# Blocks of chunk 1 between the blocks of chunk 0 in the first feed-forward of a hybrid decoder layer

## The chip, the cores and the metric

The kernel runs on all 8 cores of one Trainium2 chip, each core on 128 of the 1024 tokens and, for what needs neighbours, on the 128 before them. All cores run the same program and don't talk to each other. The metric is the device time of one execution in microseconds, that of the slowest core.

## The reference

```python
def swiglu_ffn(h, w_gu, w_down):
    gate, up = jnp.split(h @ w_gu, 2, axis=-1)
    return (jax.nn.silu(gate) * up) @ w_down

x = x + 0.5 * swiglu_ffn(rms_norm(x, ffn1_norm), ffn1_w_gu, ffn1_w_down)
h = rms_norm(x, mix_norm)
q, k, v, c_pre, b_post, u, g_attn, g_conv = split_cols(h @ w_in, IN_WIDTHS)
...
x = x + merged @ w_out                     # sliding-window attention and short convolution, gated
x = x + memory_cross_attention(rms_norm(x, xattn_norm), rms_norm(mem, mem_norm), wq, wkv, wo)
x = x + 0.5 * swiglu_ffn(rms_norm(x, ffn2_norm), ffn2_w_gu, ffn2_w_down)
return rms_norm(x, final_norm)
```

The width is 1024, the feed-forward's inner width 2816, everything is float32. Only the beginning of the first feed-forward matters here.

## The kernel before

All weights are one stream of blocks of 128 x 1024 float32 (512 KB), in the order of `stream()`. Every matmul is made from three: each operand is split into a high part (ScalarE's copy to the reduced float32, line 868) and a low part (VectorE's difference, line 1144), and `three` (lines 481 to 483) multiplies high by high, high by low and low by high. A block passes through a ring of 8 raw slots (`raw`), then of 6 slots of split blocks (`wsp`).

The feed-forward goes over 11 chunks of 256 inner columns. A chunk has four blocks of gate and up weights (`gu`), each with two of the eight slices of the contraction, and two blocks of down weights. In the first feed-forward a core has two tiles of tokens, so each `gu` block is 12 matmuls of 512 columns. The step `("gu", 0, c)` ends when its four blocks are multiplied; then ScalarE makes silu of the gate (line 932), VectorE multiplies it by the up half (line 1305, `act`), TensorE turns the product (`turn_act`, line 550) and later multiplies it by the down weights.

The first four blocks come in another form. x turned (`xT`) is needed with them: so the host packs slice kt of xT, 256 columns, with the half block that is multiplied by it, 512 columns, into one transfer of 384 KB; there are eight of these (line 385). ScalarE and VectorE split both parts of each (lines 905 to 909 and 1191 to 1196). Only the scale of the norm needs x itself (1 MB, line 390): it is squared on ScalarE (line 913) and VectorE (line 1221), the root is taken (line 917), and silu scales by its reciprocal.

The order of every engine is written out by hand. TensorE takes the four blocks of chunk 0, the four of chunk 1, `turn_act(0)`, and the four of chunk 2. On ScalarE and VectorE, `keep(upto)` emits the splits of all blocks below `upto` that aren't emitted yet, ahead of whatever follows; `after(end)` keeps up to `end + 5` (ScalarE) or `end + 4` (VectorE) and then waits until `end` blocks have been multiplied. `FIRST` and `END` of a step are its first block and the block count after which it is done. The DMA queue of SP issues the eight slices, then blocks 4 to 7, x, and blocks 8 to 11; from the next one on, each waits for the low part of the block eight places earlier in the ring. In the second feed-forward, chunk 0 and chunk 1 already stand interleaved a little (`OPENING`, and the order in `gate_up`).

Of the kernel before, what the change touches and what calls it, by code (L numbers as in the profile page):

```python
# [14 lines left out]
P = 128  # L15
D, S, F, M = 1024, 1024, 2816, 256
HALF = 512
DT, MT = D // P, M // P
# [61 lines left out]
for _step, _n in stream():  # L80
    FIRST[_step] = BLOCKS
    BLOCKS += _n
    END[_step] = BLOCKS
OPENING = ((0, 1, 3, 4), (2, 5, 6, 7))
END[("gu", 1, 0)] += 1

HALVED = 4
SLICE = 2 * P + HALF  # L90


# [25 lines left out]
AHEAD_PAIRS = [FIRST[("down", 1, c)] // 2 for c in (1, 4, 7)] + [  # L118
    FIRST[("gu", 1, 0)] // 2 + 1, FIRST[("gu", 1, 1)] // 2 + 1] + [FIRST[("down", 1, c)] // 2 for c in (0, 2, 3)]
AHEAD_AT = [FIRST[("mv", 0)] + n for n in (10, 14, 16)]  # L120
RING = [n for n in range(HALVED, BLOCKS) if n // 2 not in AHEAD_PAIRS]


def block_at(step, b):

    if step in (("gu", 1, 0), ("gu", 1, 1)):
        return FIRST[("gu", 1, 0)] + OPENING[step[2]][b]
    return FIRST[step] + b


# [7 lines left out]
def hs(h):  # L138
    return slice(h * HALF, (h + 1) * HALF)
# [6 lines left out]
def build(nc, x, mem, memT, weights, consts, places, final_gain, out):  # L146
    with ExitStack() as ctx:
# [144 lines left out]
        def early(kt):  # L292
            return first[:, kt, 0:2 * P]

        def early_half(n, k):
            return first[:, 2 * n + k, 2 * P:SLICE]

        def laid(n, count):

            at = DT * P * SLICE + (n - HALVED) * P * BLOCK  # L300
            return weights[at:at + count * P * BLOCK].rearrange("(a p n) -> p a n", a=count, p=P)

        def lows(n):
            return low_made, SPLIT_NO[n] + 1
# [61 lines left out]
        @block.sync  # L366
        def _(sp):
            def fetch(k):

                if k >= RAW:  # L370
                    n = RING[k - RAW]
                    if n in WHOLE:
                        sp.wait_ge(block_done, n + 1)
                    else:
                        sp.wait_ge(*lows(n))
                sp.dma_start(raw[:, k % RAW:k % RAW + 1, :], laid(RING[k], 1)).then_inc(raw_in[k % RAW], 16)

            def fetch_ahead(k):
                sp.wait_ge(block_done, END[("mk", 5)])
                n = 2 * AHEAD_PAIRS[k]  # L380
                sp.dma_start(ahead[:, 2 * k:2 * k + 2, :], laid(n, 2)
                             ).then_inc(ahead_in[k], 16)

            for kt in range(DT):
                sp.dma_start(first[:, kt, :], weights[kt * P * SLICE:(kt + 1) * P * SLICE].rearrange("(p n) -> p n", p=P)  # L385
                             ).then_inc(first_in[kt], 16)
            for k, n in enumerate(RING):
                fetch(k)
                if n == RAW - 1:
                    sp.dma_start(xs[:, :, :], x).then_inc(x_in, 16)  # L390
                if n in AHEAD_AT:
                    fetch_ahead(AHEAD_AT.index(n))
            sp.wait_ge(scaled_out[0], 1)
            sp.dma_start(out[:, hs(0)], result[:, hs(0)]).then_inc(out_done, 16)
            sp.wait_ge(out_done, 32)
# [82 lines left out]
        def _(pe):  # L478
# [12 lines left out]
            def rows(step, blocks, outs, tokens, source, norm=None, in_the_middle=None):  # L491

                for b in blocks:
                    n = block_at(step, b)
                    if n >= HALVED:
                        pe.wait_ge(*lows(n))
                    for k in range(2):
                        kt = 2 * b + k
                        if n < HALVED:
                            pe.wait_ge(*((half_low, n + 1), lows(n))[k])  # L500
                        if norm is not None:
                            pe.wait_ge(h_low, channel(norm, kt))
                        for o, cols in zip(outs, tokens):
                            ins = three(o, both(source, kt, cols), parts(n, k * HALF, (k + 1) * HALF),
                                        kt == 0, kt == DT - 1)
                        if k == 0 and in_the_middle:
                            in_the_middle()
                    ins.then_inc(block_done, 1)
# [17 lines left out]
            def gate_up(f, c, in_second_block):  # L526
                tiles = tiles_of(f)
                if f == 0 and c >= 2:
                    pe.wait_ge(act_made, per_tile(f, c - 1 - (c == 2), 1))
                if f == 1 and c >= 2:  # L530
                    pe.wait_ge(act_made, per_tile(f, c - 2, 0))
                order = [(c, b) for b in range(4)]
                if f == 1 and c < 2:
                    order = ([(0, 0), (0, 1), (1, 0), (0, 2), (0, 3)], [(1, 1), (1, 2), (1, 3)])[c]
                for d, b in order:
                    rows(("gu", f, d), (b,), [gu_bank(f, d, i) for i in range(len(tiles))],
                         [tok(t) for t in tiles], hT, norm=3 * f if d == 0 else None,
                         in_the_middle=in_second_block if (d, b) == (0, 1) else None)
# [317 lines left out]
        def _(e):  # L856
# [19 lines left out]
            def high(norm, kt, source):  # L876
                e.activation(hT[:, 0, kt, tok_cols(norm)], source, ACT.Copy, scale=gn[:, norm, kt:kt + 1]
                             ).then_inc(h_high, 1)
# [23 lines left out]
            e.wait_ge(made_consts, 2)  # L902
            e.activation(junk[:, 0:1], ones[:, 0:1], ACT.Copy)
            e.wait_ge(const_in, 16)
            for kt in range(2 * HALVED):
                n, k = divmod(kt, 2)
                e.wait_ge(first_in[kt], 16)
                high(0, kt, early(kt))
                e.activation(wsp[:, n, 0, hs(k)], early_half(n, k), ACT.Copy).then_inc((half_high, high_made)[k], 1)
            emitted = HALVED  # L910
            keep(RAW)
            e.wait_ge(x_in, 16)
            e.activation(junk[:, :], xs[:, 1, :], ACT.Square, accum_out=ss[:, 1:2]).then_inc(squared, 1)
# [220 lines left out]
        def _(e):  # L1134
# [53 lines left out]
                keep(END[("mk", j)] + SPLIT - 2)  # L1188

            e.memset(epst[:, :], EPS).then_inc(eps_made, 1)  # L1190
            for kt in range(2 * HALVED):
                n, k = divmod(kt, 2)
                low(0, kt, early(kt))
                e.wait_ge((half_high, high_made)[k], n + 1)
                e.tensor_tensor(wsp[:, n, 1, hs(k)], early_half(n, k), wsp[:, n, 0, hs(k)].bitcast(F32), ALU.subtract
                                ).then_inc((half_low, low_made)[k], 1)
            emitted = HALVED
            keep(SPLIT)

            steps = 0  # L1200
# [311 lines left out]

def weight_blocks(w):
    made = np.concatenate(list(blocks_in_steps(w)), 0)
    at = FIRST[("gu", 1, 0)]
    opening = made[at:at + 8].copy()
    for c in range(2):
        for b in range(4):
            made[at + OPENING[c][b]] = opening[4 * c + b]
    return made  # L1520


# [39 lines left out]
def launch_arrays(x, mem, positions, rel_bias, ffn1_norm, mix_norm, sinks, conv_w, xattn_norm, mem_norm, ffn2_norm,  # L1562
                  final_norm, **w):

    def channels(a):

        return a.reshape(a.shape[0], DT, P).transpose(2, 1, 0)

    def tokens(a):
        return a.reshape(-1, P, D).transpose(1, 0, 2)  # L1570

    blocks = weight_blocks(w)
    gains = np.stack([g.reshape(DT, P).T for g in (ffn1_norm[0], mix_norm[0], xattn_norm[0], ffn2_norm[0], mem_norm[0])], 1)
    table = np.zeros((4, BUCKETS, 4, HEADS), rel_bias.dtype)
    for g in range(4):
        table[g, :, g] = rel_bias
    limits = np.array([[STARTS[b], (STARTS + [WINDOW])[b + 1]] for b in range(BUCKETS)], np.float32)
    same = {
        "mem": tokens(mem[0]), "memT": channels(mem[0]),
        "final_gain": np.tile(final_norm.reshape(1, D), (P, 1)),  # L1580
        "consts": np.concatenate([gains.reshape(P, -1), table.reshape(P, -1), np.tile(limits, (4, 1)),
                                  channels(conv_w[0]).reshape(P, -1), np.tile(sinks.reshape(1, -1), (P, 1))], 1),
    }
    xp = np.concatenate([np.zeros((P, D), x.dtype), x[0]], 0)
    pp = np.concatenate([np.full(P, POS_PAD, positions.dtype), positions[0]], 0)
    for c in range(CORES):
        near = xp[c * P:(c + 2) * P]
        pos_q, pos_k = pp[(c + 1) * P:(c + 2) * P], pp[c * P:(c + 2) * P]
        places = np.concatenate([np.tile(pos_q, (P, 1)), np.tile(pos_k, (P, 1)), pos_q.reshape(P, 1),
                                 pos_k.reshape(2, P).T], 1)  # L1590
        xT = channels(near)
        slices = [np.concatenate([xT[:, kt, :], blocks[kt // 2, :, hs(kt % 2)]], 1) for kt in range(DT)]
        stream_of = np.concatenate([np.concatenate([a.reshape(-1) for a in slices]), blocks[HALVED:].reshape(-1)])
        yield {"x": tokens(near), **same, "weights": stream_of, "places": places}


# [15 lines left out]
```

## Time and profile before

| | us |
|---|---|
| median of 3 runs | 500.46 |
| the three runs | 499.73, 500.46, 544.3 |
| the profiled execution | 498.88 |
| its span (core 0, the slowest) | 497.1 |
| spans of all cores | 495.6 to 497.1 |
| TensorE busy | 484.9 (98%) |
| VectorE busy | 362.0 (73%) |
| ScalarE busy | 315.0 (63%) |
| GpSimd busy | 40.0 (8%) |

The span runs from the first to the last instruction of the core. Of the 12.2 us in which TensorE is not busy, some 6.5 lie behind its last matmul, and most of the others in the first 22 us. L481 in a row is line 481; PE is TensorE, PEld its weight loads, ACT ScalarE, DVE VectorE, SP the engine that issues most of the DMAs. A matmul's duration in the rows reaches into the next one's; the distance from start to start is what it costs.

### The profile page before, as it was taken

The numbers are of one execution on the slowest core, as the hardware profiler recorded it, in microseconds if no ns is written. First come the engines' busy times: TensorE is split into PE (matmuls) and PEld (weight loads), VectorE is DVE, ScalarE is ACT, GpSimd is POOL, SyncE is SP. The second block draws the span as 40 slices with busy tenths as digits, with TensorE's granted clock in tenths as the row PEclk, the third lists the DMA queues.
The fourth block names the chain that finished last, engine by engine and source line by source line (L and its number), as shares of the span: only waits on it lengthen the run. The fifth ranks groups of instructions, "written<-read, shape, count | busy, mean of one in ns | idle before, by whom it ended". The sixth has DMA issues, their size and how long they took to land.

```text
span 497.1 us, 8256 instructions; the slowest of 8 cores (495.6 to 497.1 us)
## 1 busy us (share of the span) xinstructions
PE 484.9 (98%) x2552; PEld 411.4 (83%) x2552; DVE 362.0 (73%) x463; ACT 315.0 (63%) x452; POOL 40.0 (8%) x72
## 2 busy tenths in 40 slices
PE   7899999999999999999999999999999999999994
PEld 6688888888888888988999888988888878888883
DVE  4679575876978677664335978985843979998983
ACT  5585444437535444574348898768764799888873
POOL 1003210111010000011121001200001000000001
PEclk9999999999999999999999999999999999999998
DMA  7997997745855767549587998999999999998951
GB/s 229 331 336 229 285 316 249 239 125 192 225 161 197 219 184 212 157 133 285 171 255 213 308 330 289 275 341 319 278 326 343 333 318 328 282 277 265 328 186 43
DMA packets 34874, 125.66 MB, mean 253 GB/s; under 512 B 4176, under 2 KB 4304, under 8 KB 34448
## 3 DMA queue, kind: packets, MB, share of 16 engines
q1 hardware_dynamic: 31632, 114.57, 72.5%
q0 software_dynamic: 2912, 10.23, 7.9%
q8 instruction: 22, 0.36, 0.3%
q10 hardware_dynamic: 288, 0.34, 0.2%
q14 instruction: 20, 0.16, 0.1%
HBM read 124.53 MB, written 0.59 MB: 252 GB/s over the span
## 4 chain that ended last, share of the span: by engine, by line
PE 92%; DMA 3%; ACT 2%; DVE 1%; SPq 1%; issue 1%; ACTq 0%; DVEq 0%
PE bank L481 26%; PE bank L483 26%; PE bank L482 26%; PE bank L522 6%; DMA raw<-in_weights 3%; PE bank L550 2%; PE bank L711 1%; PE bank L587 1%; ACT wsp L868 1%; PE bank L697 1%; SPq L385 1%; PE bank L605 1%; PE bank L686 1%; PE bank L816 1%; PE bank L797 1%
## 5 line engine op out<-in xcount | busy, mean ns | idle before, releaser
L868 ACT ACTIVATE wsp<-raw 128x1024 fp32r<-128x1024 f32 x188 | 196.1, 1059 | 94.1 <-PE bank L483 78.1
L1144 DVE TENSOR_TENSOR wsp<-raw,wsp 128x1024 fp32r<-128x1024 f32 x188 | 221.9, 1225 | 14.4 <-ACT wsp L868 13.2
L481 PE MATMUL bank<-wsp,hT 128*128 128x512 f32 x376 | 148.9, 396 | 3.9 <-DVE wsp L1144 2.3
L483 PE MATMUL bank<-wsp,hT 128*128 128x512 f32 x376 | 146.8, 390 | 0.0
L482 PE MATMUL bank<-wsp,hT 128*128 128x512 f32 x376 | 146.4, 389 | 0.0
L481 PEld LDWEIGHTS bank<-wsp,hT 128*128 128x128 f32 x376 | 70.6, 188 | 20.2 <-issue 6.5
L483 PEld LDWEIGHTS bank<-wsp,hT 128*128 128x128 f32 x376 | 70.6, 188 | 15.1
L482 PEld LDWEIGHTS bank<-wsp,hT 128*128 128x128 f32 x376 | 70.7, 188 | 13.8
L481 PE MATMUL bank<-wsp,actT 128*128 128x512 f32 x132 | 53.2, 403 | 0.0
L483 PE MATMUL bank<-wsp,actT 128*128 128x512 f32 x132 | 51.6, 391 | 0.0
L482 PE MATMUL bank<-wsp,actT 128*128 128x512 f32 x132 | 51.5, 390 | 0.0
L522 PE MATMUL bank<-hF,raw 128*128 128x130 f32 x256 | 30.0, 275 | 0.0
L483 PEld LDWEIGHTS bank<-wsp,actT 128*128 128x128 f32 x132 | 24.8, 188 | 5.5
L522 PEld LDWEIGHTS bank<-hF,raw 128*128 128x128 f32 x256 | 29.2, 190 | 0.1
L1305 DVE SCALAR_TENSOR_TENSOR act<-bank,rstd,sil 128x256 f32<-128x256 f32 x33 | 15.0, 481 | 19.1 <-ACT sil L932 18.7
L482 PEld LDWEIGHTS bank<-wsp,actT 128*128 128x128 f32 x132 | 24.9, 188 | 4.7
L481 PEld LDWEIGHTS bank<-wsp,actT 128*128 128x128 f32 x132 | 24.8, 188 | 4.6
L932 ACT ACTIVATE sil<-bank,rstd 128x256 f32<-128x256 f32 x33 | 14.4, 471 | 15.6 <-PE bank L483 15.6
L402 POOL DMA_DIRECT2D rep<-rel_dram x32 | 15.8, 501 | 83.1 <-DVE hot L1257 78.1
L1257 DVE SCALAR_TENSOR_TENSOR hot<-rep,held,inrange 128x1024 fp32r<-128x1024 bf16 x8 | 10.3, 1284 | 13.8 <-PE bank L587 13.7
L481 PE MATMUL bank<-memhT,wsp 128*128 128x256 f32 x64 | 18.5, 289 | 0.0
L483 PE MATMUL bank<-memhT,wsp 128*128 128x256 f32 x64 | 18.1, 283 | 0.0
(186 smaller groups left out, 529.3 us busy)
## 6 DMA issues: line engine op xcount, KB each, us to landing
raw<-in_weights SPq DMA_DIRECT2D x204, 512.0 KB, 7.5
begin<-in_weights SPq DMA_DIRECT2D x8, 384.0 KB, 7.7
ahead<-in_weights SPq DMA_DIRECT2D x3, 1024.0 KB, 12.1
rep<-rel_dram POOLq DMA_DIRECT2D x32, 64.0 KB, 6.0
xs<-in_x SPq DMA_DIRECT2D x1, 1024.0 KB, 18.3
begin<-in_mem POOLq DMA_DIRECT2D x1, 1024.0 KB, 11.7
begin<-in_memT POOLq DMA_DIRECT2D x1, 1024.0 KB, 16.7
ahead_bias<-in_weights POOLq DMA_DIRECT2D x1, 1024.0 KB, 12.4
```

The source lines that it names most:

```text
L385: sp.dma_start(first[:, kt, :], weights[kt * P * SLICE:(kt + 1) * P * SLICE].rearrange("(p n) -> p n", p=P)).then_inc(first_in[kt], 16)
L402: pool.dma_start(rep[32 * g:32 * g + 32, r % 2, :], bass.AP(rel_dram, (g * KEYS // 4 + r * KPR) * P, [[0, 32], [1, KPR * P]])).then_inc(re ...
L481: pe.matmul(o, lhs[0], rhs[0], start=start, stop=False)
L482: pe.matmul(o, lhs[0], rhs[1], start=False, stop=False)
L483: return pe.matmul(o, lhs[1], rhs[0], start=False, stop=stop)
L522: ins = pe.matmul(o[:, 0:CONV_TOK], come(block)[:, kt * P:(kt + 1) * P], hF[:, kt, :], start=kt == 0, stop=kt == DT - 1)
L550: ins = pe.transpose(turn_bank(f)[:, k * W + i * P:k * W + (i + 1) * P], act[:, c % 2, i, k * P:(k + 1) * P], ident[:, :])
L868: e.activation(wsp[:, slot(n), 0, :], come(n), ACT.Copy).then_inc(high_made, 1)
L932: e.activation(sil[:, c % 2, i, :], gu_bank(f, c, i)[:, 0:FC], ACT.Silu, scale=rstd[:, 3 if f else 0, t:t + 1]).then_inc(silu_done, 1)
L1144: e.tensor_tensor(wsp[:, slot(n), 1, :], come(n), wsp[:, slot(n), 0, :].bitcast(F32), ALU.subtract).then_inc(low_made, 1)
L1257: e.scalar_tensor_tensor(out=hot[:, :, :].rearrange("p k q -> p (k q)"), in0=rep[:, r % 2, :], scalar=lim[:, 1:2], in1=inrange[:, :], op0= ...
L1305: e.scalar_tensor_tensor(out=act[:, c % 2, i, :], in0=gu_bank(f, c, i)[:, FC:], scalar=rstd[:, 3 if f else 0, t:t + 1], in1=sil[:, c % 2, ...
```

## The change

The blocks of the first two chunks are interleaved. In the stream, chunk 0's blocks become numbers 0, 1, 3 and 5, chunk 1's 2, 4, 6 and 7. The eight slices still carry chunk 0's blocks with xT, and they are issued in pairs: slices 0 to 3, block 2, slices 4 and 5, block 4, slices 6 and 7, block 6, x, block 7, block 8 and so on. TensorE multiplies in the order of the numbers, and the splits on ScalarE and VectorE follow it. `END[("gu", 0, 0)]` becomes 6, since chunk 0 is done with block 5; `turn_act(0)` stays where it was, behind the eight blocks of both chunks.

```diff
-OPENING = ((0, 1, 3, 4), (2, 5, 6, 7))
+OPENING = (((0, 1, 3, 5), (2, 4, 6, 7)), ((0, 1, 3, 4), (2, 5, 6, 7)))
+END[("gu", 0, 0)] += 2
 END[("gu", 1, 0)] += 1
...
-HALVED = 4
+SLICED = OPENING[0][0]
...
-RING = [n for n in range(HALVED, BLOCKS) if n // 2 not in AHEAD_PAIRS]
+RING = [n for n in range(BLOCKS) if n not in SLICED and n // 2 not in AHEAD_PAIRS]
...
+            fetch_slices(0)
+            fetch_slices(1)
             for k, n in enumerate(RING):
                 fetch(k)
-                if n == RAW - 1:
+                if n + 1 in SLICED:
+                    fetch_slices(SLICED.index(n + 1))
+                if n == SLICED[-1] + 1:
                     sp.dma_start(xs[:, :, :], x).then_inc(x_in, 16)
...
                 order = [(c, b) for b in range(4)]
+                if f == 0 and c < 2:
+                    order = ([(0, 0), (0, 1), (1, 0), (0, 2), (1, 1), (0, 3)], [(1, 2), (1, 3)])[c]
                 if f == 1 and c < 2:
                     order = ([(0, 0), (0, 1), (1, 0), (0, 2), (0, 3)], [(1, 1), (1, 2), (1, 3)])[c]
...
-            for kt in range(2 * HALVED):
-                n, k = divmod(kt, 2)
-                e.wait_ge(first_in[kt], 16)
-                high(0, kt, early(kt))
-                e.activation(wsp[:, n, 0, hs(k)], early_half(n, k), ACT.Copy).then_inc((half_high, high_made)[k], 1)
-            emitted = HALVED
+            for j, n in enumerate(SLICED):
+                keep(n)
+                for k in range(2):
+                    e.wait_ge(first_in[2 * j + k], 16)
+                    high(0, 2 * j + k, early(2 * j + k))
+                    e.activation(wsp[:, n, 0, hs(k)], early_half(j, k), ACT.Copy).then_inc((half_high, high_made)[k], 1)
+                emitted = n + 1
             keep(RAW)
             e.wait_ge(x_in, 16)
             e.activation(junk[:, :], xs[:, 1, :], ACT.Square, accum_out=ss[:, 1:2]).then_inc(squared, 1)
```

VectorE's loop over the slices changes in the same way, and the host packs the blocks in the new order.

## Rows read from the trace of the kernel before

**Rows 1.** Page, busy share of the DMA engines in 40 slices of the span.
```profile
DMA  7997997745855767549587998999999999998951
```

**Rows 2.** Windows: busy us and count of each engine, clock, DMA; TensorE's waits after 46 us.
```profile
44.00:250.00 206.00, 206.00 (x1074) 175.65 (x1073) 143.30 (x184) 101.19 (x136) 22.52 (x40) 1.00 0.70 209
...
PE bank L481 <- DVE wsp L1144: 1.3, 2, 0.8
```

**Rows 3.** Timeline of TensorE in the opening: start us, duration us, instruction [idle before].
```profile
16.98 0.47 PE L481 MATMUL bank<-wsp,hT 128*128 128x512 f32 x1 [0.54 <-DVE wsp L1195]
...
21.16 0.47 PE L481 MATMUL bank<-wsp,hT 128*128 128x512 f32 x1 [1.01 <-DVE wsp L1144]
...
31.91 0.39 PE L483 MATMUL bank<-wsp,hT 128*128 128x512 f32 x1
32.37 0.63 PE L550 MATMUL bank<-ident,act 128*128 128x128 f32 x4
32.76 0.48 PE L481 MATMUL bank<-wsp,hT 128*128 128x512 f32 x1
```

**Rows 4.** Timeline of ScalarE, from block 7's split to the splits behind silu.
```profile
23.69 1.06 ACT L868 ACTIVATE wsp<-raw 128x1024 fp32r<-128x1024 f32 x1 [0.61 <-DMA raw<-in_weights]
26.43 1.06 ACT L913 ACTIVATE junk<-xs 128x1024 bf16<-128x1024 f32 x1 [1.67 <-DMA xs<-in_x]
...
27.89 0.29 ACT L917 ACTIVATE rstd<-ss,epst 128x2 f32<-128x2 f32 x1 [0.32 <-DVE sil L1221]
28.39 1.06 ACT L868 ACTIVATE wsp<-raw 128x1024 fp32r<-128x1024 f32 x1 [0.20 <-DMA raw<-in_weights]
29.47 1.28 ACT L932 ACT_TABLE_LOAD   x1
30.77 0.84 ACT L932 ACTIVATE sil<-bank,rstd 128x256 f32<-128x256 f32 x2
31.50 3.91 ACT L868 ACTIVATE wsp<-raw 128x1024 fp32r<-128x1024 f32 x4
```

**Rows 5.** Timeline of VectorE: low parts 7, 8 and 10, the square, the product.
```profile
25.37 1.23 DVE L1144 TENSOR_TENSOR wsp<-raw,wsp 128x1024 fp32r<-128x1024 f32 x1 [0.17 <-DVE flow L1216]
26.52 1.22 DVE L1221 SCALAR_TENSOR_TENSOR sil<-xs 128x1024 f32<-128x1024 f32 x1
...
29.55 1.23 DVE L1144 TENSOR_TENSOR wsp<-raw,wsp 128x1024 fp32r<-128x1024 f32 x1 [0.70 <-ACT wsp L868]
31.35 0.88 DVE L1305 SCALAR_TENSOR_TENSOR act<-bank,rstd,sil 128x256 f32<-128x256 f32 x2 [0.57 <-ACT sil L932]
...
35.11 1.23 DVE L1144 TENSOR_TENSOR wsp<-raw,wsp 128x1024 fp32r<-128x1024 f32 x1 [0.17 <-DVE dlow L1232]
```

**Rows 6.** Issue of block 10: duration ns, start us, and the time to landing.
```profile
L376 SPq DMA_DIRECT2D raw<-in_weights x1: 527/527/527, 10.0 to 10.0; - x1
...
DMA to landing us min/median/max: 21.0/21.0/21.0
```

**Rows 7.** Waits of TensorE on core 4 up to 46 us: us, times, longest.
```profile
PE bank L550 <- DVE act L1305: 1.1, 1, 1.1
```

**Rows 8.** Clock (third from the right): core 0's end, core 4's end, warm-up of cores 0 and 1.
```profile
490.19 0.39 PE L483 MATMUL bank<-wsp,actT 128*128 128x512 f32 x1
...
492.00:494.00 2.00, 0.00 (x0) 0.00 (x0) 0.83 (x3) 1.27 (x4) 0.00 (x0) 0.71 0.01 4
...
490.00:491.00 1.00, 0.05 (x1) 0.00 (x0) 0.80 (x3) 0.37 (x2) 0.92 (x1) 1.00 0.00 0
...
495.00:497.00 2.00, 0.00 (x0) 0.00 (x0) 0.00 (x0) 0.00 (x0) 0.00 (x0) 0.54 0.20 76
...
5.00:5.50 0.50, 0.50 (x7) 0.50 (x7) 1.00 0.78 234
...
6.50:7.00 0.50, 0.50 (x4) 0.50 (x3) 1.00 1.09 252
7.00:7.50 0.50, 0.50 (x6) 0.50 (x5) 1.00 1.02 246
```

More of the change, by code:

```diff
@@ L120 @@
 AHEAD_AT = [FIRST[("mv", 0)] + n for n in (10, 14, 16)]
-RING = [n for n in range(HALVED, BLOCKS) if n // 2 not in AHEAD_PAIRS]
+RING = [n for n in range(BLOCKS) if n not in SLICED and n // 2 not in AHEAD_PAIRS]
 def block_at(step, b):
-    if step in (("gu", 1, 0), ("gu", 1, 1)):
-        return FIRST[("gu", 1, 0)] + OPENING[step[2]][b]
+    if step[0] == "gu" and step[2] < 2:
+        return FIRST[("gu", step[1], 0)] + OPENING[step[1]][step[2]][b]
     return FIRST[step] + b
@@ L298, in laid @@
         def laid(n, count):
-            at = DT * P * SLICE + (n - HALVED) * P * BLOCK
+            at = DT * P * SLICE + (n - sum(m < n for m in SLICED)) * P * BLOCK
             return weights[at:at + count * P * BLOCK].rearrange("(a p n) -> p a n", a=count, p=P)
@@ L382, in fetch_ahead, with fetch_slices @@
                              ).then_inc(ahead_in[k], 16)
-            for kt in range(DT):
-                sp.dma_start(first[:, kt, :], weights[kt * P * SLICE:(kt + 1) * P * SLICE].rearrange("(p n) -> p n", p=P)
-                             ).then_inc(first_in[kt], 16)
+            def fetch_slices(j):
+                for kt in (2 * j, 2 * j + 1):
+                    sp.dma_start(first[:, kt, :],
+                                 weights[kt * P * SLICE:(kt + 1) * P * SLICE].rearrange("(p n) -> p n", p=P)
+                                 ).then_inc(first_in[kt], 16)
+            fetch_slices(0)
+            fetch_slices(1)
             for k, n in enumerate(RING):
                 fetch(k)
-                if n == RAW - 1:
+                if n + 1 in SLICED:
+                    fetch_slices(SLICED.index(n + 1))
+                if n == SLICED[-1] + 1:
                     sp.dma_start(xs[:, :, :], x).then_inc(x_in, 16)
@@ L494, in rows @@
                     n = block_at(step, b)
-                    if n >= HALVED:
+                    if n not in SLICED:
                         pe.wait_ge(*lows(n))
@@ L498, in rows @@
                         kt = 2 * b + k
-                        if n < HALVED:
-                            pe.wait_ge(*((half_low, n + 1), lows(n))[k])
+                        if n in SLICED:
+                            pe.wait_ge(*((half_low, SLICED.index(n) + 1), lows(n))[k])
                         if norm is not None:
@@ L1190, in _ @@
             e.memset(epst[:, :], EPS).then_inc(eps_made, 1)
[L1191 to L1197, printed above, removed]
+            for j, n in enumerate(SLICED):
+                keep(n)
+                for k in range(2):
+                    low(0, 2 * j + k, early(2 * j + k))
+                    e.wait_ge(*((half_high, j + 1), (high_made, n + 1))[k])
+                    e.tensor_tensor(wsp[:, n, 1, hs(k)], early_half(j, k), wsp[:, n, 0, hs(k)].bitcast(F32),
+                                    ALU.subtract).then_inc((half_low, low_made)[k], 1)
+                emitted = n + 1
             keep(SPLIT)
@@ L1514, in weight_blocks @@
     made = np.concatenate(list(blocks_in_steps(w)), 0)
[L1515 to L1519, printed above, removed]
+    for f in range(2):
+        at = FIRST[("gu", f, 0)]
+        opening = made[at:at + 8].copy()
+        for c in range(2):
+            for b in range(4):
+                made[at + OPENING[f][c][b]] = opening[4 * c + b]
     return made
@@ L1591, in launch_arrays @@
         xT = channels(near)
-        slices = [np.concatenate([xT[:, kt, :], blocks[kt // 2, :, hs(kt % 2)]], 1) for kt in range(DT)]
-        stream_of = np.concatenate([np.concatenate([a.reshape(-1) for a in slices]), blocks[HALVED:].reshape(-1)])
+        slices = [np.concatenate([xT[:, kt, :], blocks[SLICED[kt // 2], :, hs(kt % 2)]], 1) for kt in range(DT)]
+        others = [n for n in range(BLOCKS) if n not in SLICED]
+        stream_of = np.concatenate([np.concatenate([a.reshape(-1) for a in slices]), blocks[others].reshape(-1)])
         yield {"x": tokens(near), **same, "weights": stream_of, "places": places}
```

## The prediction

> **What bounds the kernel now.** I read the page first, then TensorE's waits by stretch, then its instructions in the opening, then what ScalarE and VectorE do ahead of its last wait there, then the landings and the clock. TensorE is the bound: from 44 to 250 us it is busy for 206.00 of 206 us while the DMA engines have room, and after 46 us it waits for VectorE's low parts for 1.3 us in all [rows 2]. Any time lost in the opening is therefore lost at the end, and a gain would be kept.
>
> In the opening the DMA engines are full from the second slice of the page on [rows 1], and TensorE outruns them. The reader is to see three things in TensorE's rows [rows 3]. It waits for parts of blocks (0.54 us at 16.98, 1.01 us at 21.16, each ended by VectorE's low part). From 21.16 it runs four blocks, 48 matmuls, up to 32.14: 0.229 us each, 2.75 us a block. Then the turning of chunk 0's product (line 550) starts at 32.37, after a short wait, and block 8 at 32.76. On another core, that wait for VectorE's `act` is 1.1 us [rows 7]. So the end of the opening is already set by a second chain, that of chunk 0's activations, and not by the eight blocks alone.
>
> That chain [rows 4, 5]: x lands and is squared at 26.43 (I call this time T), VectorE's square of the other tile starts at 26.52, the root at 27.89, ScalarE splits block 8 at 28.39, loads a table at 29.47 (1.28 us), runs silu at 30.77; VectorE's product follows at 31.35 and TensorE turns it at 32.37.
>
> **The matmuls and the transfers.** Nothing is added or removed: eight slices, 12 matmuls a block, the same splits. What moves is their order. Ahead of the end of block 7 the queue on SP carries 8 slices of 384 KB and four blocks of 512 KB in both kernels. The slices' bytes come first now; afterwards blocks 2 and 4 come between them, so blocks of weights 2, 3 and 4 land earlier by 256 KB. But x (1024 KB) is now issued ahead of block 7 rather than behind it, in the same queue. Block 7 was split at 23.69 as soon as it landed, and x was squared at 26.43 as soon as it landed: 2.74 us for 1024 KB [rows 4]. By bytes, x lands half of that earlier, near 25.0, and block 7 lands when x did, at T, which is 2.7 us later than now. SP has issued block 10 by 10.5 [rows 6], and no issue up to there waits for a slot, so its order costs nothing else; the next fetches wait for low parts that come earlier than now (block 2's instead of block 4's), which only fills the queue sooner.
>
> TensorE then: block 7's high part is made at T. Its low part starts 1.16 us later (28.39 to 29.55) and takes 1.23 us, so it is ready at T + 2.4 = 28.8 [rows 4, 5]. The blocks before it are done by then: block 4 now ends 3.5 MB of weights and slices and is multiplied from 21.16; afterwards it ends 3.25 MB, 0.7 us earlier at the rate above, so blocks 4, 5 and 6 run from about 20.5 for 3 x 2.75 us, to 28.7 [rows 3]. Block 7 runs from about 28.9 to 31.7. The reordering by itself is worth 32.1 - 31.7 = 0.4 us, no more, since the last block of the eight still comes at the end of 6 MB.
>
> **The activations of chunk 0.** `END[("gu", 0, 0)] += 2` is true to the new order (block 5 is now the last of chunk 0), but `after(6)` also has ScalarE make three splits ahead of silu, blocks 8, 9 and 10, where `after(4)` made one. And `keep(RAW)` stands ahead of the square of x, so the square now waits for block 7, although x is there. On VectorE, `split_positions` keeps up to block 7 before `square_halo`. Step by step from T, each step with its present spacing [rows 4, 5]:
> - block 7's high part T, its low part T + 1.16, VectorE's square + 1.15 (25.37 to 26.52): T + 2.31
> - the root + 1.37 (26.52 to 27.89): T + 3.68; the first split after it + 0.29: T + 3.97
> - two more splits at 0.98 each (3.91 us for four at 31.50): the third starts at T + 5.93; the table load 1.08 after that start: T + 7.01
> - silu + 1.30, VectorE's product + 0.58, TensorE's turn + 1.02: T + 9.91 = 36.3.
>
> It was 32.37, so TensorE's line 550 starts 4.0 us later. Block 10 must have landed at T + 5.93 = 32.4; it lands at 31.0 (10.0 + 21.0) [rows 6], so the queue does not hold it. What is queued behind line 550 on TensorE is everything: block 8's matmuls follow in program order. TensorE's idle time is 36.3 - 31.7 = 4.6 us, where the largest now is 1.0.
>
> Is the 4.0 given back? VectorE's `distances()` and its kept low parts follow its product; low part 9 is now made before the product instead of in `distances()`, so that VectorE shifts by one low part (1.23 us) less than TensorE. Blocks 8 and 9 are ready during the stall. Low part 10 starts at 35.11 now, 3.76 us after the product at 31.35 [rows 5]; without low part 9 between them that is some 2.6, so it runs from 37.9 to 39.2, against a use at 36.7 + 2 x 2.75 = 42.2. So no second stall, and none of the first is recovered: the next 206 us have no idle time on TensorE to shrink [rows 2]. Low end of the stall: block 7 lands earlier than T, but block 10's landing at 31.0 then holds the chain: 31.0 + 1.08 + 1.30 + 0.58 + 1.02 = 35.0, still + 2.6. High end: the block lands 1 us later than T: + 5.0.
>
> **The clock.** A 4.6 us pause of TensorE is not in this trace before its end, so its price is bounded. At the end it shows: core 0's last matmul starts at 490.19, ends by 490.6, and the mean granted clock of 492 to 494 is 0.71, so the fall from full to half (2.4 to 1.2 GHz) came near 492.8, 2.3 us after; core 4 stops at 490.05 and falls near 495.2 (mean 0.54 over 495 to 497), 5.1 us after [rows 8]. With 4.6 us of pause, between the two, I expect some cores to fall and some not. The price: in the warm-up, where the clock column shows no step, core 0 goes to 7 matmuls a half microsecond from 5.0, core 1 still has 4 at 6.5 and 6 from 7.0 [rows 8], after a start at 1.5. A cold stretch of up to 5.5 us at half speed costs 2.7 us; nothing is the low end. I take 1.5 for the slowest core, since the cores' spans lie within 1.5 us of each other and any one with a fall can become the slowest.
> The Trainium skill (TensorE: Matmul & The Clock Gate, Part 1) says that an idle TensorE is put back to half its clock and must be busy again before it is released; the trace's end agrees. By that rule the sum is + 5.5, and if the pause passed without a fall it would be + 4.0.
>
> **The sum.** 498.88 us is the profiled execution (span 497.1 and 1.8 around it): + 4.0 + 1.5 = 504.4. The median of the runs shown, 500.46, lies 1.6 above the profiled one, so 506.0.
>
> **The rivals.**
> - Stall without the clock: every step above, but the fall misses the cores that decide, or comes so late in the pause that it costs under 0.5. For it: core 4 held the full clock for 5.1 us [rows 8]. Against: all the slowest cores must miss. 500.46 + 4.0 = 504.5.
> - Not slower: the activation chain is not late. It is decided at silu: it must start by 30.8, so block 10 would have to land by 30.8 - 1.30 - 1.08 = 28.4 instead of 31.0, and block 7 by 30.8 - 8.3 = 22.5. Then only the 0.4 gained remains: 500.1. For it: blocks 2 to 4 do land early, and x too. Against: the bytes ahead of block 10 are the same 7.5 MB, through engines that are full already [rows 1].
> - Given back later: TensorE's waits after 46 us, 1.3 and 0.2 us, are absorbed, because the late stages' transfers had more lead [rows 2]. 506.0 - 1.5 = 504.5. Against: the ring is eight blocks deep in both kernels, so the lead is capped; in 44 to 250 it is TensorE that paces the queue.
> - Worse: the block behind x is later than T by more than 1 us and the clock stays half for longer, or falls on most cores and delays VectorE's next turn: 509 to 512. Only if the opening's transfers run slower with x in the middle.
>
> **Numbers.** Stall with clock 0.60 (506.0; its own range 504.8 to 508), stall alone or partly given back 0.28 (504.5), not slower 0.04 (500.1), worse 0.08. The range: 502.8 (stall at its low end of 2.6) to 508.8 (5.0 + 2.7 at both ends, 508.2, and some of the last case). Two per cent is about what a measurement of this kernel tells from no change, 10 us here: faster by more 0.005, within 0.955, slower by more 0.04. I expect a small loss, near 1.1%.
>
> **What would show it.** In the changed kernel's trace: ScalarE's split of block 7 near 26.4 with a wait for its transfer ahead, and the square of x behind it without one; three splits between the root and the table load; the table load near 33.4 and the turn at line 550 near 36.3 with 4.5 us of idle time before it, released by VectorE's `act`; the granted clock of 36 to 41 under 1 on some cores. The step is wrong if block 7 lands before 25, if line 550 starts before 35, if the clock stays at 1.00 on all cores, or if the distance between the spans of the two kernels is not that of line 550.

## The result and the profile after

The changed kernel takes 505.73 us (median of four runs, 505.17 to 507.78); the kernel before, 500.1 us beside it. The ratio is 1.0132, with a 95% interval from 1.0113 to 1.0152: 1.3% slower. Predicted were 506.0 us. In some executions, whatever the kernel, the cores of one die take several per cent longer at a lower clock; the ratios leave these out, as here the 544.3 us among the four runs of the kernel before, whose median is 499.73 us without it. The plain quotient of the medians is then 1.012, inside the interval. The spans of the eight cores are 501.6 to 503.8 us (before 495.6 to 497.1); I compare core 0 with core 0, whose span grew from 497.1 to 503.1.

ScalarE of core 0 in the changed kernel, from block 7's split to silu (timeline: start us, duration us, instruction, idle time before and what ended it); it answers to [rows 4]:

```profile
26.85 1.06 ACT L878 ACTIVATE wsp<-raw 128x1024 fp32r<-128x1024 f32 x1 [3.91 <-DMA raw<-in_weights]
27.82 1.04 ACT L924 ACTIVATE junk<-xs 128x1024 bf16<-128x1024 f32 x1
...
30.54 0.30 ACT L928 ACTIVATE rstd<-ss,epst 128x2 f32<-128x2 f32 x1 [1.58 <-DVE sil L1233]
30.74 2.94 ACT L878 ACTIVATE wsp<-raw 128x1024 fp32r<-128x1024 f32 x3
33.70 1.28 ACT L943 ACT_TABLE_LOAD   x1
34.99 0.84 ACT L943 ACTIVATE sil<-bank,rstd 128x256 f32<-128x256 f32 x2
```

ScalarE stands idle for 3.91 us until block 7 lands. The square of x follows without a wait: x was there already (issued at 7.3, landed 18.2 us later, at 25.5). Then come the wait for VectorE's square, three splits in place of one, the table and silu. VectorE of the same core, answering to [rows 5]:

```profile
28.02 1.23 DVE L1155 TENSOR_TENSOR wsp<-raw,wsp 128x1024 fp32r<-128x1024 f32 x1 [3.20 <-ACT wsp L878]
29.16 1.22 DVE L1233 SCALAR_TENSOR_TENSOR sil<-xs 128x1024 f32<-128x1024 f32 x1
...
35.59 0.88 DVE L1317 SCALAR_TENSOR_TENSOR act<-bank,rstd,sil 128x256 f32<-128x256 f32 x2 [1.34 <-ACT sil L943]
...
38.14 1.23 DVE L1155 TENSOR_TENSOR wsp<-raw,wsp 128x1024 fp32r<-128x1024 f32 x1 [0.17 <-DVE dlow L1244]
```

And TensorE of core 0, answering to [rows 3], with the second turn and a late one:

```profile
14.64 0.47 PE L489 MATMUL bank<-wsp,hT 128*128 128x512 f32 x1 [0.83 <-DVE wsp L1155]
29.39 0.47 PE L489 MATMUL bank<-wsp,hT 128*128 128x512 f32 x1 [0.91 <-DVE wsp L1155]
...
32.00 0.39 PE L491 MATMUL bank<-wsp,hT 128*128 128x512 f32 x1
36.60 1.09 PE L560 MATMUL bank<-ident,act 128*128 128x128 f32 x4 [4.21 <-DVE act L1317]
...
38.34 0.63 PE L491 MATMUL bank<-wsp,hT 128*128 128x512 f32 x1
38.77 0.63 PE L489 MATMUL bank<-wsp,hT 128*128 128x512 f32 x1
...
50.28 0.60 PE L560 MATMUL bank<-ident,act 128*128 128x128 f32 x4
...
454.42 0.38 PE L560 MATMUL bank<-ident,act 128*128 128x128 f32 x2
```

The same two late turns in the kernel before:

```profile
43.76 0.60 PE L550 MATMUL bank<-ident,act 128*128 128x128 f32 x4
...
447.98 0.38 PE L550 MATMUL bank<-ident,act 128*128 128x128 f32 x2
```

These turns, with the first one of the kernel before at 32.37 [rows 3], are the whole account. The first is late by 36.60 - 32.37 = 4.23 us. The second is late by 50.28 - 43.76 = 6.52 us, so 2.29 us more came between them. At 450 us it is 6.44, and the spans differ by 6.0: nothing is added after the second turn and almost nothing comes back. The 2.29 us are the clock. Windows of core 0 (busy us of TensorE, its weight loads, VectorE, ScalarE, GpSimd; then granted clock, DMA share, GB/s), answering to [rows 8]:

```profile
34.00:36.00 2.00, 0.00 (x0) 0.00 (x0) 0.66 (x3) 1.99 (x4) 0.00 (x0) 0.66 0.94 322
36.00:38.00 2.00, 1.40 (x6) 1.33 (x7) 1.86 (x8) 2.00 (x4) 0.00 (x0) 0.50 0.97 350
38.00:40.00 2.00, 2.00 (x6) 1.57 (x5) 1.76 (x3) 1.90 (x4) 0.00 (x0) 0.50 0.58 225
40.00:42.00 2.00, 2.00 (x7) 1.56 (x6) 1.78 (x4) 0.00 (x0) 0.00 (x0) 0.64 0.77 211
42.00:44.00 2.00, 2.00 (x11) 1.61 (x10) 1.78 (x4) 1.06 (x1) 0.77 (x1) 1.00 0.39 117
```

A window counts every matmul that reaches into it: six or seven at half the clock, eleven at the full one. From start to start a matmul of block 8 takes 0.43 us (38.34 to 38.77), and 0.23 at the full clock. The clock fell on all eight cores, and the two with the longest spans, 5 and 7, are those on which it stayed at 0.50 longest behind the pause.

### The profile page after: what moved, and what is told of

The parts are those of the page before. It is cut to its first block, busy times and chain, and to the rows that moved or that the text cites. A ratio compares the mean times of both kernels' runs of the same rounds, so it can differ in the third digit from the quotient of the medians.

```text
span 503.8 us, 8256 instructions; the slowest of 8 cores (501.6 to 503.8 us)
## 1 busy us (share of the span) xinstructions
PE 487.1 (97%) x2552; PEld 413.4 (82%) x2552; DVE 362.3 (72%) x463; ACT 314.5 (62%) x452; POOL 40.5 (8%) x72
## 4 chain that ended last, share of the span: by engine, by line
PE 89%; DMA 4%; ACT 2%; issue 2%; SPq 2%; DVE 1%; ACTq 0%; DVEq 0%
PE bank L489 25%; PE bank L491 25%; PE bank L490 25%; PE bank L530 6%; DMA raw<-in_weights 4%; PE bank L560 2%; PE bank L721 1%; PE bank L597 1%; SPq L387 1%; PE bank L707 1%; PE bank L615 1%; PE bank L696 1%; PE bank L826 1%; PE bank L807 1%; ACT wsp L878 1%
```

## The experiments

Two suspects were open, each with a place in the diff: x goes ahead of block 7 (with its square behind block 7's split), and two more splits stand ahead of silu. A third is the interleaving itself. The first two were undone in the changed kernel, one by one and together, which leaves the interleaving alone; and they were made in the kernel before, one by one and together, which is the change without the interleaving. The kernel before, run beside them, had medians of 499.06 us (first four) and 498.91 us (last four).

**Two splits less ahead of silu.** ScalarE's loop; VectorE's likewise:

```diff
                 for c in range(CHUNKS):
-                    after(END[("gu", f, c)])
+                    if (f, c) == (0, 0):
+                        keep(END[("gu", f, c)] + SPLIT - 1 - 2)
+                        e.wait_ge(block_done, END[("gu", f, c)])
+                    else:
+                        after(END[("gu", f, c)])
```

> The changed kernel, with ScalarE and VectorE each making two blocks' splits less (blocks 9 and 10; 8 and 9) ahead of chunk 0's activations, as before the change. My theory: the late turn of chunk 0 (36.6 us against 32.4 on core 0) is made of two additive parts, block 7 landing behind x (about 2.3 us) and two more splits ahead of silu at 0.98 us each. Then line 560's first turn comes 2.0 us earlier, near 34.6, TensorE's pause shrinks from 4.2 to 2.2 us, the granted clock falls on few cores or none, and the time is 502.4 to 503.5. Rival (the order of transfers alone costs it, the splits lie beside a wait for DMA): the turn stays near 36.5 and the time at 505.7.

Measured: 502.46 us, ratio 1.0071 (1.0056 to 1.0086). ScalarE and TensorE of core 0 in this kernel:

```profile
30.79 1.04 ACT L878 ACTIVATE wsp<-raw 128x1024 fp32r<-128x1024 f32 x1
31.85 1.28 ACT L947 ACT_TABLE_LOAD   x1
```
```profile
34.76 0.63 PE L560 MATMUL bank<-ident,act 128*128 128x128 f32 x4 [2.31 <-DVE act L1325]
```

The wait shrank as expected, by 1.84 us to a turn at 34.76. The clock did not follow the expectation: it fell on five of the eight cores, after pauses of only 2.3 us.

**x behind block 7 again.**

```diff
-                if n == SLICED[-1] + 1:
+                if n == RAW - 1:
                     sp.dma_start(xs[:, :, :], x).then_inc(x_in, 16)
```

> The changed kernel, with x issued behind block 7 again, as before the change; three splits still stand ahead of silu. My theory: block 7 is split near 24 instead of 26.9 and the root comes near 28 instead of 30.5; the three splits now wait for block 10, which lands near 31.0, so silu starts near 33.4 and the turn near 35.1, 1.5 us earlier than in the changed kernel; pause of TensorE near 3.8 us, clock falls on some cores; 503.5 to 505. Rival (the place of x alone explains the loss): turn at 32.5 and 500 to 500.5. Rival (the place of x does not matter): 505.7.

Measured: 504.36 us, ratio 1.0094 (1.0074 to 1.0115). The turns came at 34.2 to 35.9. On core 7, ScalarE:

```profile
28.14 0.29 ACT L928 ACTIVATE rstd<-ss,epst 128x2 f32<-128x2 f32 x1 [0.25 <-DVE sil L1233]
28.90 1.06 ACT L878 ACTIVATE wsp<-raw 128x1024 fp32r<-128x1024 f32 x1 [0.47 <-DMA raw<-in_weights]
30.68 2.26 ACT L878 ACTIVATE wsp<-raw 128x1024 fp32r<-128x1024 f32 x2 [0.72 <-DMA raw<-in_weights]
```

The root is early again, but the splits behind it now wait for their transfers (0.47 and 0.72 us), which in the changed kernel had landed by then. Of the 2.7 us that the root gains on this core (30.88 to 28.14), silu keeps 1.1 (35.33 to 34.25), somewhat less than the 1.5 that the theory gave the turn. The clock fell on seven cores. Neither undoing by itself brings the time back.

**Both.**

> Both: x behind block 7, and two splits less ahead of silu. What is left of the change is the interleaving itself. My theory: every cause of the stall is gone; first turn near 32.4, waiting up to 1.3 us for act, clock at 1.00 on all cores, 500.1 +- 0.5. Rival (multiplying chunk 1's blocks between chunk 0's, or taking them between the slices, costs by itself): 502 or more. Rival (it gains what it was to gain, 1 us or more): 499.0 or less.

Measured: 499.35 us against 499.06, ratio 1.0007 (0.9998 to 1.0017), clock at 1.00 from 34 to 42 us on all cores. The interleaving stays, and costs nothing that can be measured. Does it gain anything that only the wait for `act` hides? On core 0 it looks so:

```profile
30.27 0.39 PE L491 MATMUL bank<-wsp,hT 128*128 128x512 f32 x1
33.06 0.63 PE L560 MATMUL bank<-ident,act 128*128 128x128 f32 x4 [2.41 <-DVE act L1325]
```

The last matmul of block 7 starts at 30.27, where in the kernel before it started at 31.91 [rows 3], 1.6 us later, and the wait for `act` is now 2.41 us. But core 0 is the exception. Core 1 in this kernel, then in the kernel before:

```profile
32.40 0.40 PE L491 MATMUL bank<-wsp,hT 128*128 128x512 f32 x1
32.63 0.60 PE L560 MATMUL bank<-ident,act 128*128 128x128 f32 x4
```
```profile
31.18 0.39 PE L483 MATMUL bank<-wsp,hT 128*128 128x512 f32 x1
32.21 0.63 PE L550 MATMUL bank<-ident,act 128*128 128x128 f32 x4 [0.64 <-DVE act L1305]
```

Here the eight blocks end 1.2 us later, and the turn follows them without a wait. Over the eight cores of one execution each, that last matmul starts between 30.25 and 32.40 us (median 31.1), and in the kernel before between 30.10 and 31.91 (median 30.9). So no gain of the interleaving is shown, not even a hidden one.

**x stays ahead of block 7, but is squared ahead of its split**, and two splits less ahead of silu:

```diff
-            keep(RAW)
+            keep(RAW - 1)
             e.wait_ge(x_in, 16)
...
                 step(e.tensor_copy(fhigh[:, :], ihigh[:, :]), e.tensor_copy(flow[:, :], ilow[:, :]))
-                keep(SPLIT + 2)
```

> The changed kernel with x still ahead of block 7 in the queue, but x is squared ahead of block 7's split on ScalarE and VectorE, and two splits less stand ahead of silu. My theory: what hurt was not that x comes early, but that its square stood behind block 7's split; the square starts near 25, the root near 26.5, blocks 7 and 8 are split as they land, silu near 30.7, turn near 32.3, no fall of the clock, 500.1 +- 0.5. Rival (block 7's late landing alone holds the turn): turn at 34 or later, 502 or more.

Measured: 499.42 us, ratio 1.0005 (0.9995 to 1.0015). The turns of the eight cores come at 31.8 to 33.3. TensorE now waits elsewhere, on core 0:

```profile
30.07 0.47 PE L489 MATMUL bank<-wsp,hT 128*128 128x512 f32 x1 [1.72 <-DVE wsp L1159]
...
32.92 0.60 PE L560 MATMUL bank<-ident,act 128*128 128x128 f32 x4
```

The wait for `act` is gone (two other cores keep 0.3 and 0.4 us of it) and one for block 7's low part stands in its place, 1.72 us here and 0.4 to 1.5 on five other cores. With the order of the splits right, an early x costs nothing that can be measured; it moves the wait from one chain to the other. Neither of these two kernels beats the one before by a measurable amount. Both times lie a little under the 500.1 +- 0.5 us that were expected; that figure stood on a kernel before at 500.1 us, and beside these runs it took 499.06.

**The pause filled, to price the clock.**

```diff
+                    if (f, c) == (0, 1):
+                        for _ in range(24):
+                            pe.matmul(bank[7][:, 0:P], ones[:, :], ones[:, :], start=True, stop=True)
                     if c >= 1:
                         turn_act(f, c - 1)
```

> The changed kernel with 24 matmuls of ones by ones (128 columns, into a bank that nobody reads then) between the eighth block and the first turn, some 3.4 us of work at the rate of the warm-up's end; they fill the pause and delay nothing. My theory: the changed kernel loses 4.2 us by the wait and 1.8 to 2.4 us by matmuls at half the clock behind it (from the first to the second turn 13.7 us instead of 11.4 on core 0). With the pause filled, the first turn stays near 36.6, the granted clock stays at 1.00 from 36 to 42 on all cores, the second turn comes near 48.0, and the loss against the kernel before is 4.2 to 4.6 us, a ratio of 1.0085 to 1.009. Rival (the clock column describes nothing that costs time, or falls whatever TensorE does): the ratio stays at 1.013.

The fillers were longer than I had reckoned, so this was no clean test: on core 0,

```profile
32.38 5.52 PE L631 MATMUL bank<-ones 128*128 128x128 f32 x48
37.74 0.60 PE L560 MATMUL bank<-ident,act 128*128 128x128 f32 x4
```

5.4 us in place of 3.4 (the row counts each of the 24 matmuls twice), and the turn had to wait for them. The clock stayed at 1.00 on all cores, and the second turn came 11.35 us behind the first. No ratio is on record for it. With 16 fillers:

> The changed kernel with 16 instead of 24 matmuls of ones in the pause. The 24 took 5.4 us (0.224 us each) and pushed the turn from 36.6 to 37.7; 16 take 3.6 us and end before act is there. My theory: first turn at 36.5, waiting some 0.5 us, clock at 1.00 on all cores, second turn near 47.9 (11.35 us later, as with 24), ratio to the kernel before 1.0085 to 1.0095 against 1.013 of the changed kernel. Rival (the fillers only move the loss elsewhere): 1.011 or more.

Measured: 503.24 us, ratio 1.0081 (1.0065 to 1.0097). Core 7, the slowest:

```profile
32.54 3.73 PE L631 MATMUL bank<-ones 128*128 128x128 f32 x32
36.92 0.63 PE L560 MATMUL bank<-ident,act 128*128 128x128 f32 x4 [0.65 <-DVE act L1320]
...
36.00:38.00 2.00, 1.35 (x10) 1.10 (x9) 1.89 (x8) 2.00 (x4) 0.00 (x0) 1.00 1.01 346
```

The turn is as late as in the changed kernel (there 36.94 on this core) and the clock is 1.00 from 34 to 42 us on every core. The loss drops from 1.32% to 0.81%: of 500 us, some 2.5 us were the clock (the two intervals leave 1.3 to 3.8) and 4.1 the wait itself. This kernel still computes everything; the fillers' sums are never read.

**The parts alone, in the kernel before.** x ahead of block 7 (`if n == RAW - 2:`); two more splits ahead of silu (`+ 2` in the `keep` of the first diff, on both engines); both. For their first runs no ratio is on record, only traces:

> The kernel before with one edit: x is issued ahead of block 7. Blocks are not interleaved, one split stands ahead of silu. My theory: block 7 lands when x did and the square stands behind its split: root near 30.3, table load near 31.6, silu near 32.9, turn near 34.5, 2.1 us later than in the kernel before, pause up to 2.7 us; a ratio of 1.004 to 1.008, the upper end if the clock falls. Rival (the place of x hurts only together with the interleaving): 1.000.

> The kernel before with one edit: ScalarE and VectorE make two blocks' splits more ahead of chunk 0's activations (three ahead of silu instead of one); x stays behind block 7. My theory: the third split waits for block 10, which lands near 31.0, silu starts near 33.4 instead of 30.8, the turn near 35.1, pause near 2.9 us: 2.7 us of wait and on some cores a fall of the clock, ratio 1.0055 to 1.0095. Rival (splits ahead of silu are hidden by waits for transfers): 1.000 to 1.002.

> The kernel before with both edits (x ahead of block 7, three splits ahead of silu) and no interleaving. My theory: the interleaving itself is worth nothing that can be measured, so this loses what the change loses: turn near 36.5, pause near 4.2 us, clock down on all cores behind it, ratio 1.012 to 1.014. Rival (the interleaving gives back part of what the two others cost, or costs part of it itself): outside 1.011 to 1.015.

Timed again:

> The kernel before with only x ahead of block 7, timed again. Its first profile showed turns at 33.6 to 34.9 with pauses of 1.7 to 2.3 us and the clock down on two cores. My theory: 2.1 us of wait and up to 1.6 us where the clock fell, ratio 1.004 to 1.007. Rival (hurts only together with the interleaving): 1.000.

> The kernel before with only three splits ahead of silu instead of one, timed again. Its first profile showed pauses of 3.1 to 4.1 us and the clock down on all cores. My theory: a wait for block 10's landing behind which the turn comes 2.7 us late, and up to 2.7 us of clock, ratio 1.007 to 1.011. Rival (hidden by waits for transfers): 1.002 or less.

> The kernel before with x ahead of block 7 and three splits ahead of silu, no interleaving, timed again: in its first profile seven of eight cores turned at 35.2 to 36.6 after pauses of 3.9 to 4.2 us. My theory: the interleaving is worth nothing, ratio 1.012 to 1.014, as the changed kernel's 1.013. Rival (it gives back or costs part): outside 1.011 to 1.015.

| | time, us | ratio (95%) | pause before the first turn, us | cores whose clock fell |
|---|---|---|---|---|
| x early alone | 502.49 | 1.0066 (1.0049 to 1.0083) | 2.1 to 2.4 | 6 |
| three splits alone | 504.42 | 1.0107 (1.0091 to 1.0122) | 3.1 to 4.4 | 8 |
| both, no interleaving | 505.38 | 1.0120 (1.0100 to 1.0141) | 3.9 to 4.2 | 8 |
| the change itself | 505.73 | 1.0132 (1.0113 to 1.0152) | 3.9 to 4.2 | 8 |

Both together lose what the change loses, with no block interleaved: the two ratios differ by 0.12%, less than the half-width of either interval. An interleaving that costs or gives back some 0.4% would not show here; the kernel that keeps it alone, with both parts undone, bounds it more closely (0.9998 to 1.0017). ScalarE and TensorE of core 2 in the kernel with both parts and no interleaving repeat the changed kernel's rows within 0.2 us:

```profile
26.69 1.06 ACT L868 ACTIVATE wsp<-raw 128x1024 fp32r<-128x1024 f32 x1 [3.86 <-DMA raw<-in_weights]
...
30.57 2.93 ACT L868 ACTIVATE wsp<-raw 128x1024 fp32r<-128x1024 f32 x3
33.52 1.28 ACT L936 ACT_TABLE_LOAD   x1
```
```profile
36.43 1.08 PE L550 MATMUL bank<-ident,act 128*128 128x128 f32 x4 [4.20 <-DVE act L1313]
50.12 0.60 PE L550 MATMUL bank<-ident,act 128*128 128x128 f32 x4
```

The two parts don't add up (0.66 and 1.07 against 1.20%). Where x stays behind block 7, the third split waits for its block's landing; slowest core of the kernel with three splits alone:

```profile
28.50 1.04 ACT L868 ACTIVATE wsp<-raw 128x1024 fp32r<-128x1024 f32 x1
29.75 1.06 ACT L868 ACTIVATE wsp<-raw 128x1024 fp32r<-128x1024 f32 x1 [0.21 <-DMA raw<-in_weights]
31.65 1.06 ACT L868 ACTIVATE wsp<-raw 128x1024 fp32r<-128x1024 f32 x1 [0.83 <-DMA raw<-in_weights]
```

With x early, the root is so late that blocks 9 and 10 are there, and the two splits cost 1.85 us (the table load at 33.70, and at 31.85 without them). And each of the three pays for the clock, which is no sum either.

## Why the prediction held, and where it did not

- **The bound.** A loss in the opening is a loss at the end: 6.52 us at 50 us, 6.44 at 450, with TensorE's waits for low parts after the opening still 1.3 us. The rival in which 1.5 us are given back did not happen.
- **Block 7 lands when x did, and the square stands behind its split.** On core 0 at 26.85 against T = 26.43, so 0.4 us later than the bytes gave; x itself landed at 25.5, predicted 25.0. Undoing either the place or the order removes the loss, once the two splits are gone too.
- **The chain from T.** Predicted T + 9.91 for the turn, measured 36.60 - 26.85 = 9.75. Two terms were slightly too large: the step from the root to the first split (0.29 taken, 0.20 measured) and the three splits up to the table load (3.04 taken, 2.96 measured). They offset a part of the 0.4 us of the landing: 36.3 predicted, 36.60 measured.
- **Block 10 does not hold the queue.** So it is in the changed kernel (three splits in 2.94 us without a wait). The bound of + 2.6 us that I gave its landing is what happens with x behind block 7: turns at 34.2 to 35.9 against 35.0.
- **What the interleaving is worth.** Predicted 0.4 us; this step failed. In the changed kernel the eight blocks ended no sooner: on core 0 the last matmul starts at 32.00 against 31.91, and over the eight cores the median is 31.9 against 30.9. With x behind block 7 again they end no sooner either (31.1). The step reckoned from core 0 alone. Its wait of 1.01 us at 21.16 [rows 3], after which the four blocks run without a pause, stands on that core only: on the seven others the traces show, between 14 us and the first turn, one wait of TensorE, of 0.17 us. And "still comes at the end of 6 MB" is not so: by the sizes given there, block 7 ends 5 MB in the kernel before. What did follow from the trace is that a gain could hardly count: TensorE waited for `act` before its first turn on seven of eight cores, 0.2 to 1.1 us. I had named this second chain, but did not draw that from it. The 0.4 us did not enter the sum.
- **The pause.** 4.6 us predicted, 4.2 measured: block 7 ended 0.6 us later, the turn came 0.3 us later, and the row counts idle time only from the end of the last matmul's duration, 0.16 us behind its share.
- **The clock.** This is the term that was mis-sized: 1.5 us taken, 2.3 measured between the first two turns of core 0, 2.9 on core 5 and some 2.5 by the filled pause. I expected it to fall on some cores; it fell on all. The rival without a price for the clock did not happen: the clock stayed full only in the filled kernels, and the one with 16 fillers took 503.24 us, near the 502.9 that this rival's + 4.0 gives over the 498.91 beside it. Of the signs, the last one (the spans differ by as much as line 550 starts later) does not hold, 6.0 against 4.23 us; it contradicted the sum, which has the clock's price on top.
- **The total.** That 506.0 and 505.73 lie so close is in part luck. 5.5 us were summed; the medians without the run of 544.3 us differ by 6.0, the spans of core 0 by 6.0 and those of the slowest cores by 6.7. So the sum was 0.5 to 1.2 us too small. The base of 500.46 us was too high, as the kernel before took 499.73 beside the changed one and 498.91 to 499.06 beside the experiments. The two errors nearly cancel.
- **That nothing is late behind the stall.** Low part 10 starts at 38.14, predicted 37.9, and no core waits again before 48 us.

The windows of core 0 above show the clock fall within the pause of 4.2 us, stand at 0.50 before the turn at 36.6 and rise only after 41, with TensorE busy again. The Trainium skill (TensorE: Matmul & The Clock Gate, Part 1) says that an idle TensorE falls to half its clock and has to be busy again to be released. These windows agree with that. The shorter pauses of the last section agree only in part, since some cores with a pause of 2.3 us kept the full clock.

## What to carry to other kernels

When work is put between other work, look for the counts that hang on where a step ends ("keep so many ahead of this one"): they move other instructions ahead of a short chain that everything waits for. Here an end count raised by two put two splits of 1 us ahead of silu, and x moved ahead of block 7 in the queue put the wait for block 7 ahead of a square whose data was already there. Before ordering a bound engine's work better, check which chain releases its next step: if it is another one, a gain can only lengthen the wait for it. Look at that on every core: the wait of 1.0 us from which this change's gain was reckoned, and the 1.6 us that it seemed to gain, were core 0's, and the other cores did not bear them out. And price a new pause of TensorE above its length: here 4.2 us of pause cost 6.5 on core 0.

## What the runs showed of the hardware that I had not expected

The clock can fall after short pauses, and even after the pause is over. With two splits less (core 0), TensorE paused for 2.31 us and turned at 34.76; half-microsecond windows around it:

```profile
34.00:34.50 0.50, 0.00 (x0) 0.00 (x0) 0.50 (x2) 0.50 (x1) 0.00 (x0) 1.00 0.98 320
...
35.50:36.00 0.50, 0.50 (x4) 0.41 (x3) 0.50 (x1) 0.50 (x2) 0.00 (x0) 1.00 0.91 360
36.00:36.50 0.50, 0.50 (x3) 0.42 (x2) 0.50 (x1) 0.50 (x1) 0.00 (x0) 0.59 1.12 401
```

The clock is still full while the engine stands still, and falls more than 1 us after it has started again. From the first to the second turn this core then took 47.74 - 34.76 = 12.98 us, where 11.39 is the time at the full clock. Seven cores of this kernel paused for 2.31 to 2.34 us, and it fell on five of them. In the kernel with only x moved, it fell on six of the seven cores that paused for 2.31 to 2.35 us, and in the first execution of that same kernel on two of six. In the kernel with both undone it fell on none, but there only core 0 paused that long (2.41 us). So the length of the pause alone does not decide it. What does is open; no run was made for it. In the changed kernel, with all eight fallen, the time from the first turn to the second was 12.65 to 14.26 us, so a fall cost 1.3 to 2.9 us.
